# First-norm sums on transposed tokens, a value product with transposed output, and contiguous weight blocks in an eight-core decoder block

**Profile.** One profiled execution on the slowest core, in us unless ns is written; L12 is line 12 of the kernel. 1 busy time (PEld: TensorE's weight loads), 2 busy tenths in 40 slices (PEclk: granted clock), 3 DMA queues, 4 the chain that ended last, 5 costly groups with the idle time before them and its releaser, 6 DMA issues.

```text
span 267.5 us, 3147 instructions; the slowest of 8 cores (261.7 to 267.5 us)
## 1 busy us (share of the span) xinstructions
PE 250.5 (94%) x1160; PEld 202.4 (76%) x1160; DVE 215.7 (81%) x208; ACT 184.8 (69%) x200; POOL 15.0 (6%) x22
## 2 busy tenths in 40 slices
PE   6399989997999999999999999999999999999990
PEld 4278668775777888888888887788888888887780
DVE  3492546887657899999889987999999988889874
ACT  3354676967994986844987667698958577676913
POOL 0000070058100000000000000000000000000000
PEclk9669999997999999999999999999999999999997
DMA  5999999999973865577899999999999999999702
GB/s 109 257 359 311 310 326 343 348 331 345 345 282 153 314 240 184 228 300 307 278 300 338 328 345 333 349 344 344 343 343 333 354 331 330 327 326 332 230 0 80
DMA packets 13119, 78.12 MB, mean 292 GB/s; under 512 B 1456, under 2 KB 1712, under 8 KB 4400
## 3 DMA queue, kind: packets, MB, share of 16 engines
q1 hardware_dynamic: 12816, 77.59, 86.0%
q10 hardware_dynamic: 288, 0.34, 0.4%
HBM read 77.39 MB, written 0.52 MB: 291 GB/s over the span
## 4 chain that ended last, share of the span: by engine, by line
PE 74%; DMA 14%; ACT 3%; DVE 3%; POOL 2%; issue 2%; SPq 0%; DVEq 0%; ACTq 0%
PE proj_ps L362 36%; DMA w_raw<-in_w_stream 14%; PE sum_ps L382 10%; PE wide_ps L362 8%; PE sum_ps L362 8%; PE turn_ps L420 4%; PE wide_ps L382 4%; PE sum_ps L498 3%; ACT w_hi L646 2%; DVE w_lo L884 2%; PE wide_ps L477 2%; POOL q L314 1%; POOL rope_a L308 1%; DVE x L1174 0%; DVE k_twice L1154 0%
## 5 line engine op out<-in xcount | busy, mean ns | idle before, releaser
L884 DVE TENSOR_TENSOR w_lo<-w_raw,w_hi 128x2048 fp32r<-128x2048 f32 (+2 forms) x82 | 161.6, 2001 | 22.9 <-ACT w_hi L646 22.4
L646 ACT ACTIVATE w_hi<-w_raw 128x2048 fp32r<-128x2048 f32 (+1 forms) x80 | 135.2, 1719 | 37.6 <-DMA w_raw<-in_w_stream 32.8
L362 PE MATMUL proj_ps<-w_hi,a_hi 128*128 128x512 f32 x160 | 44.9, 403 | 1.0 <-ACT w_hi L646 1.0
L362 PE MATMUL proj_ps<-w_lo,a_hi 128*128 128x512 f32 x160 | 43.7, 395 | 0.6 <-DVE w_lo L884 0.6
L362 PE MATMUL proj_ps<-w_hi,a_lo 128*128 128x512 f32 x160 | 43.9, 397 | 0.0
L362 PEld LDWEIGHTS proj_ps<-w_lo,a_hi 128*128 128x128 f32 x160 | 30.1, 190 | 8.4 <-DVE w_lo L884 2.1
L362 PEld LDWEIGHTS proj_ps<-w_hi,a_lo 128*128 128x128 f32 x160 | 30.5, 191 | 6.9 <-DVE a_lo L896 0.2
L362 PEld LDWEIGHTS proj_ps<-w_hi,a_hi 128*128 128x128 f32 x160 | 29.0, 189 | 6.8 <-ACT w_hi L646 1.1
L382 PE MATMUL sum_ps<-w_hi,b_hi 128*128 128x512 f32 x44 | 17.2, 391 | 0.0
L382 PE MATMUL sum_ps<-w_hi,b_lo 128*128 128x512 f32 x44 | 17.1, 389 | 0.0
L382 PE MATMUL sum_ps<-w_lo,b_hi 128*128 128x512 f32 x44 | 12.2, 389 | 0.0
(11 more groups left out here) (159 smaller groups left out, 303.3 us busy)
## 6 DMA issues: line engine op xcount, KB each, us to landing
w_raw<-in_w_stream SPq DMA_DIRECT2D x68, 1024.0 KB, 14.5
w_raw<-in_w_stream SPq DMA_DIRECT2D x12, 256.0 KB, 9.7
h_f<-in_xt_own SPq DMA_DIRECT2D x2, 256.0 KB, 5.6
hp_f<-in_xt_prev SPq DMA_DIRECT2D x2, 256.0 KB, 9.0
x<-in_x_own SPq DMA_DIRECT2D x1, 512.0 KB, 18.1
x_prev<-in_x_prev SPq DMA_DIRECT2D x1, 512.0 KB, 19.2
u_t<-in_g_final SPq DMA_DIRECT2D x1, 512.0 KB, 12.2
out_tokens<-x SPq DMA_DIRECT2D x1, 256.0 KB, 2.5
```

What stands on the lines that cost most here:

```text
L362: last = nc.tensor.matmul(out, st[:, k, :], weights[meets_low][:, cols(k)], start=(k == 0 and j == 0), stop=(k == KT - 1 and j == len(pass ...
L646: nc.scalar.activation(w_hi[i % HI_SLOTS][:, part], w_raw[i % RAW_SLOTS][:, part], ACT.Copy).then_inc(w_hi_ready, step)
L884: V.tensor_tensor(lo, raw, hi.bitcast(F32), ALU.subtract).then_inc(w_lo_ready, end - first)
```

**Starting point.**

- time, three runs: 270.1, 272.7, 295.92 us; median 272.7
- profiled execution: 269.31 us, span 267.5 us on its slowest core (core 2); cores 261.7 to 267.5
- busy, core 2: TensorE 94%, VectorE 81%, ScalarE 69%, GpSimd 6%
- DMA: 78.12 MB, 86% of the 16 engines' span on the main queue
- DMA by stretch: 0 to 13 us 177 GB/s, 30 to 55 us 335, 75 to 97 us 220, 97 to 130 us 263, 130 to 200 us 338
- token transfers: x and x_prev 512 KB each, landing 18.1 and 19.2 us after their issue
- chain of work that ended last: TensorE 74%, DMA 14%, ScalarE 3%, VectorE 3%, GpSimd 2%

**Reference program.**

```
h = rms_norm(x, g_mix)                                   # [1024, 1024] tokens x features, fp32
cb, cc, cx, q, k, v, gate_c, gate_a = split(h @ w_in)    # widths 1024 x4, 256, 256, 1024, 1024
conv_out = (cb * causal_depthwise_conv(cc * cx, conv_w, 3 taps)) @ w_conv_out
q, k = partial_rotary(q), partial_rotary(k)              # 16 query heads, 4 key heads, head size 64
s = where(in_window_of_128, q k^T / 8, -1e30)            # own 128 tokens and the 128 before
probs = softmax([s, sink])[..., :-1]
attn_out = (probs @ v) @ w_attn_out
merged = sigmoid(gate_c) * conv_out + sigmoid(gate_a) * attn_out
x = x + merged @ w_o
h = rms_norm(x, g_ffn);  g, up = split(h @ w_gate_up)    # 2816 each
x = x + (silu(g) * up) @ w_down
out = rms_norm(x, g_final)
```

**Modification.**

- The first norm's squares are taken of the transposed tokens h_f and hp_f (without gain) by ScalarE; GpSimd adds 1024 columns down to 128 in three steps, and two small matmuls with a column of ones put both sums into wide_ps, from inside cc0. x_prev is no longer loaded, and x is loaded after gc0.
- The gained tokens go to buffers of their own (h_g, hp_g).
- The keys are turned once (4 transposes, two key heads in each), no longer doubled (8 transposes).
- VectorE multiplies the probabilities by the inverse denominator before they are turned; the value product has v as its stationary operand and the turned probabilities as the moving one, 256 columns wide, with the two key heads of a pair in the lower and the upper 64 partitions of the output. It comes out transposed in sum_ps, so the attention's result is neither multiplied on leaving PSUM nor turned. Query heads and rows of w_attn_out are reordered to match.
- The turns of the probabilities move into the middle of the projections.
- The warm-up is 34 matmuls, not 12.
- Each weight transfer and each half of the transposed tokens reads one contiguous block.

```diff
-WARM_UP = 12
+WARM_UP = 34
...
-                    sp.dma_start(w_raw[slot][:, part], w_stream[i][:, part]).then_inc(part_loaded(i, j)[0], 16)
+                    here = w_stream[i, P * part.start:P * part.stop].rearrange("(p n) -> p n", p=P)
+                    sp.dma_start(w_raw[slot][:, part], here).then_inc(part_loaded(i, j)[0], 16)
...
-                sp.dma_start(tiles(dst, half), src[:, cols(half)].rearrange("p (k t) -> p k t", t=P)
+                sp.dma_start(tiles(dst, half), src[half].rearrange("p (k t) -> p k t", t=P)
...
             sp.dma_start(table[:], table_d).then_inc(table_loaded, 16)
-            sp.dma_start(x[:], x_own_d).then_inc(x_loaded, 16)
-            sp.dma_start(x_prev[:], x_prev_d).then_inc(prev_loaded, 16)
             for i in range(2, CHUNKS):
                 load_weights(i)
+                if i == AT["gc0"]:
+                    sp.dma_start(x[:], x_own_d).then_inc(x_loaded, 16)
...
+            G.memset(ones[:], 1.0).then_inc(ones_ready, 1)
+            for which in range(2):
+                pool.wait_ge(first_squared, which + 1)
+                for n, width in enumerate((N, N // 2, N // 4)):
+                    if n:
+                        pool.wait_ge(square_sums, 3 * which + n)
+                    s = token_squares[which]
+                    G.tensor_tensor(s[:, 0:width], s[:, 0:width], s[:, width:2 * width], ALU.add
+                                    ).then_inc(square_sums, 1)
...
-                rope(k_twice[:, own, :, 0, :], own, n)
-                pool.wait_ge(rope_step, 4 * n + 4)
-                G.tensor_copy(k_twice[:, own, :, 1, :], k_twice[:, own, :, 0, :]).then_inc(k_ready, 1)
+                rope(k[:, own, :, :], own, n)
...
+            def sum_squares():
+                pe.wait_ge(ones_ready, 1)
+                pe.wait_ge(square_sums, 6)
+                for which in range(2):
+                    last = nc.tensor.matmul(wide_ps[:, which:which + 1], token_squares[which][:, 0:P], ones[:],
+                                            start=True, stop=True)
+                last.then_inc(mean_ready, 1)
+
+            k8("cc0", [own_bank("cc0"), halo_bank(0, (halo_ready, 2))], between=sum_squares)
...
             def turn_probs(g, free):
-                pe.wait_ge(exp_done, 5 * g + 4)
+                pe.wait_ge(probs_scaled, g + 1)
...
             def weigh_values(g):
                 pe.wait_ge(pt_ready, 2 * g + 2)
-                if g % 2:
-                    pe.wait_ge(attn_ready, g)
-                else:
+                if g % 2 == 0:
                     pe.wait_ge(*((halo_read, 4) if g == 0 else (halo_u, 2)))
-                for t in range(GROUP):
-                    out = sum_ps[:, (g * GROUP + t) * HEAD:(g * GROUP + t + 1) * HEAD]
-                    for own, pt in ((0, pt_prev), (1, pt_cur)):
-                        last = nc.tensor.matmul(out, pt[g % 2][:, t, :], v[:, own, g * HEAD:(g + 1) * HEAD],
+                for own, pt in ((0, pt_prev), (1, pt_cur)):
+                    for odd in range(2):
+                        kv_head = g // 2 * 2 + odd
+                        last = nc.tensor.matmul(sum_ps[odd * HEAD:(odd + 1) * HEAD, 2 * g * P:2 * (g + 1) * P],
+                                                v[:, own, kv_head * HEAD:(kv_head + 1) * HEAD],
+                                                pt[g % 2][:, 2 * odd:2 * odd + 2, :].rearrange("p t q -> p (t q)"),
                                                 start=(own == 0), stop=(own == 1))
...
-            turn_probs(0, (q_t_ready, 1))
             pe.wait_ge(q_read, 2)
-            k8("cx1", [own_bank("cx1"), halo_bank(3, (halo_u, 1))])
+            k8("cx1", [own_bank("cx1"), halo_bank(3, (halo_u, 1))], between=lambda: turn_probs(0, (q_t_ready, 1)))
...
-            def turn_attention():
-                for half in range(2):
-                    pe.wait_ge(attn_ready, 2 * half + 2)
-                    pe.wait_ge(y_ready, half + 1)
-                    turn(f"attn{half}", quarters(attn, half))
...
             split_h(0)
-            split_high(0, 0, 2)
+            split_high(0, 0, 1)
             split_h(1)
-            split_high(0, 2)
+            square_first(0, h_f)
+            split_high(0, 1)
             split_prev(0)
             split_prev(1)
+            square_first(1, hp_f)
...
-            act.wait_ge(x_loaded, 16)
-            nc.scalar.activation(first_square_out[:], x[:], ACT.Square, accum_out=ssq[:, 0:1]).then_inc(squared, 1)
-            act.wait_ge(prev_loaded, 16)
-            act.wait_ge(squared, 1)
-            nc.scalar.activation(first_square_out[:], x_prev[:], ACT.Square, accum_out=ssq[:, 1:2]).then_inc(squared, 1)
-            act.wait_ge(squared, 2)
+            act.wait_ge(mean_ready, 1)
             act.wait_ge(rms_ready, 1)
-            nc.scalar.activation(rms[:, 0:2], ssq[:, 0:2], ACT.Sqrt, scale=1.0 / D, bias=eps[:]).then_inc(rms_ready, 1)
+            nc.scalar.activation(rms[:, 0:2], wide_ps[:, 0:2], ACT.Sqrt, scale=1.0 / D, bias=eps[:]).then_inc(rms_ready, 1)
...
+                dve.wait_ge(inv_ready, g + 1)
+                s = scores[g % 2]
+                V.tensor_tensor(s[:], s[:], inv_denom[:, h].unsqueeze(2).to_broadcast([P, GROUP, P]), ALU.mult
+                                ).then_inc(probs_scaled, 1)
...
-            def leave_attention(g):
-                dve.wait_ge(pv_done, g + 1)
-                dve.wait_ge(inv_ready, g + 1)
-                c = slice(g * GROUP * HEAD, (g + 1) * GROUP * HEAD)
-                V.tensor_tensor(attn[:, c].rearrange("p (t d) -> p t d", d=HEAD),
-                                sum_ps[:, c].rearrange("p (t d) -> p t d", d=HEAD),
-                                inv_denom[:, head_cols(g)].unsqueeze(2).to_broadcast([P, GROUP, HEAD]), ALU.mult
-                                ).then_inc(attn_ready, 1)
```

More of the change, by code:

```diff
@@ L69 @@
 AHEAD = HI_SLOTS
-WARM_UP = 12
-TURNS = ["k0", "k1", "q0", "q1", "p0", "p1", "u0", "p2", "u1", "p3", "cb0",
-         "cb1", "attn0", "attn1", "merged0", "merged1", "x2_0", "x2_1"] + [f"act{p}" for p in range(PAIRS)]
+WARM_UP = 34
+TURNS = ["k", "q0", "q1", "p0", "u0", "p1", "p2", "u1", "p3", "cb0",
+         "cb1", "merged0", "merged1", "x2_0", "x2_1"] + [f"act{p}" for p in range(PAIRS)]
 TURN = {name: i + 1 for i, name in enumerate(TURNS)}
@@ L161, in block_kernel @@
         eps, first_mean = sb("eps", [P, 1]), sb("first_mean", [P, 1])
+        ones = sb("ones", [P, 1])
         ssq = sb("ssq", [P, 5])
@@ L252, in head_cols, with attn_t @@
             return slice(g * GROUP, (g + 1) * GROUP)
+        def attn_t(half):
+            return sum_ps[:, cols(half)].rearrange("p (t q) -> p t q", t=4)
         by_group = lambda ap: ap.rearrange("p (t w k) -> p t w k", t=GROUP, w=2)
@@ L442, in _ @@
             k8("kv", [(kv_ps[1], OWN, ()), (kv_ps[0], PREV, ())], ready=("h0", "prev0"), steps=KT)
[L443 removed]
+            def sum_squares():
[6 more added lines that the diff above has]
+            k8("cc0", [own_bank("cc0"), halo_bank(0, (halo_ready, 2))], between=sum_squares)
             pe.wait_ge(table_loaded, 16)
             pe.wait_ge(rstd_ready, 1)
[L447 removed]
+            nc.tensor.matmul(wide_ps[:, 2:3], halo_rows, rstd[:, 1:2], start=True, stop=True).then_inc(halo_rstd_done, 1)
             def turn_keys():
[L450 removed]
+                pe.wait_ge(rope_step, 8)
                 pe.wait_ge(first_table_loaded, 16)
[L452 to L454 removed]
+                turn("k", [k[:, own, 2 * c:2 * c + 2, :].rearrange("p g d -> p (g d)")
+                           for c in range(2) for own in range(2)])
             def turn_queries(half):
                 pe.wait_ge(rope_step, 4 * (3 + half))
[L459 removed]
+                if half:
+                    pe.wait_ge(k_t_ready, 1)
                 turn(f"q{half}", quarters(q, half))
@@ L473, in score @@
                     pe.wait_ge(scores_merged, g)
-                for t in range(GROUP):
[L475 to L479, removed]
+                for j in range(2):
+                    for odd in range(2):
+                        slot = 2 * odd + j
+                        rows = slice(odd * HEAD, (odd + 1) * HEAD)
+                        last = nc.tensor.matmul(wide_ps[:, slot * 2 * P:(slot + 1) * 2 * P],
+                                                q_t[rows, 2 * g + j, :],
+                                                k_t[rows, g // 2, :, :].rearrange("p a k -> p (a k)"),
+                                                start=True, stop=True)
                 last.then_inc(scores_done, 1)
             def turn_probs(g, free):
-                pe.wait_ge(exp_done, 5 * g + 4)
+                pe.wait_ge(probs_scaled, g + 1)
                 pe.wait_ge(*free)
@@ L655, in split_h @@
                 act.wait_ge(gained, half + 1)
-                copy(tiles(a_hi, half), tiles(h_f, half), split_hi)
+                copy(tiles(a_hi, half), tiles(h_g, half), split_hi)
             def split_prev(half):
```

(40 more changed lines are left out.)

98 lines of the change are left out of this document (47 added, 51 removed).

**Effect.** The kernel now needs 2.9% less time.

The changed kernel takes 263.97 us (median of four runs) against 272.28 us before. Some runs fall in a slower state, in which the cores of a die run at a lower clock, and every range, ratio and difference in this document leaves them out. The changed kernel then takes 263.3 to 264.1 us (median 263.9) and the kernel before 270.1 to 272.7 (median 271.9). The ratio of the two is 0.971, 95% interval 0.963 to 0.979: faster. On a second chip the kernel before took 265.7 to 266.6 us (median 266.2) and the changed one 261.1 to 262.1 (median 261.2): ratio 0.983, interval 0.978 to 0.988. The direction holds on both. The size is nearly 8 us on the first and 4.5 (by the ratio) to 5 us (by the medians) on the second, where the interval doesn't settle whether it is more than 2%.

A forecast was written before the change was run, and what follows sets the result against it. Three limits at once were claimed, naming TensorE (94% busy) and early weight transfers (about 335 GB/s). Terms 3 + 0.7 + 2.8 + 0.9 - 1 = 6.4 us, blocks 0.5; from about 271, forecast 264.5 us, range 259 to 269.5.

The forecast's parts named there:

- the layout: Weight and token transfers: contiguous blocks keep the row length per partition and were given 0.5 us.
- the token transfers: Ahead of the third weight chunk: two of 512 KB, 3.1 us at 335 GB/s; one goes, one moves later.
- the wait before the query turn: Before the query transposes: TensorE idled 2.2 us for the query rotation, late because ScalarE sat in a weight split.
- The start: Up to the first query transposes: 3 us less TensorE idle time, with clock and contiguous-block gains counted besides.
- the clock's 1.4: Behind the query-rotation idle: 12 matmuls took 4.33 us, later ones 2.97; part of 1.4 us may return, 0.7 counted.
- The longer warm-up: Before kv: keeps the clock high for its matmuls, but cc0 then waits for its weights anyway: 0.
- The attention: Value product 4 x 0.7 = 2.8 us less, eight transposes 0.9 us less, 1 us taken off for VectorE's scaling.
- On a stream that stays ordered as before to the end.: Weight stream to the kernel's end: order unchanged while the summed gain of 6.4 us is taken; no separate size.
- The other side: Sum of squares waits for GpSimd inside cc0, VectorE limits through attention, eating everything: 274 us; slower 0.07.

**Why the prediction was right, and where its steps missed.**

The forecast was 264.5 us from a start of 271, and 264.0 us was measured. (Its terms add up to 6.9 us, which gives 264.1 us; the stated total takes off only 6.5.) The total is right to 0.5 us, against the times that it started from. The mechanism is right in kind: TensorE's idle time near the start with the low clock behind it, and a cheaper attention. The step that failed is the split of the start's gain: the layout was mis-sized (0.5 us in the forecast, 1.2 to 1.9 us in the runs), the token transfers were taken for nearly the whole, and the wait before the query turn was put down to ScalarE alone.

**The main cause.** On the median core the changed kernel is 6.7 us ahead where attention ends and the feed-forward part begins. With the old attention put back, and the new start kept, it is 2.3 us behind the changed kernel there; so the attention gives 2.3 us and the start (sums, transfers, layout) about 4.3. The 4.3 us compares traces of two chips, though the changed kernel's own traces from both agree up to there within 0.1 us. The times of one chip say the same: there the new start with the old attention took 262.9 us, 3.3 us less than the kernel before (ratio 0.990, interval 0.985 to 0.994), and the changed kernel another 1.7 us less. What the start removes is TensorE's idle time, about 1 us between 20 and 55 us and most of it between 55 and 75 us, and the fall of the clock behind it. In the kernel before, TensorE idled 1.7 to 3.1 us in those 20 us on every core, before the first query turn or before the turn of the first probabilities. On six cores the granted clock then fell (0.91 or 0.92 over the 20 us), and on the slowest one 12 matmuls took 4.33 instead of 2.75 us. With the new start and the old attention TensorE was busy for all of these 20 us, at a clock of 1.00, on all eight cores. The Trainium skill describes this clock as a gate that follows how busy TensorE has just been (TensorE: Matmul & The Clock Gate, "Part 1: The HAM clock gate"); the traces agree on most cores, with the clock at 0.76 in the 7 us around that idle stretch on core 4 and at 1.00 in the changed kernel, but two cores of the kernel before idled 2.4 and 2.7 us and kept 1.00. On core 4, first before, then after (length, busy TensorE, weight loads, VectorE, ScalarE, GpSimd; clock, DMA):

```profile
55.00:62.00 7.00, 4.81 (x17) 3.71 (x16) 5.34 (x3) 5.00 (x4) 5.43 (x5) 0.76 0.98 334
```

```profile
55.00:62.00 7.00, 7.00 (x35) 5.31 (x34) 4.64 (x4) 4.84 (x4) 2.69 (x4) 1.00 1.00 338
```

**What the waits hung on.** The prediction says that the query rotation started late because ScalarE sat in a weight split. That is half of it. ScalarE's copy of the queries was done 3.2 to 3.7 us before TensorE needed them turned (4.7 us in the changed kernel), and GpSimd's rotation takes 1.9 us when nothing disturbs it, so by these numbers it would have been in time. It took 5.0 to 5.3 us on the four cores that waited and 3.1 us on the four that didn't, as two of its operations lasted until VectorE's weight subtraction beside them had ended (2.55 us in place of 0.46). The wait before the first probabilities is ScalarE's own: its exponentials stood behind a weight split that waited for its transfer (1.9 us on the core shown).

**The start, counted as 3 us plus 0.7 of the clock's 1.4, plus 0.5 for contiguous blocks: 4.2 us.** The sum is right and the shares are not. The 3 us were to be there at the first query transposes, where the median core was 2.2 us ahead; the rest came behind them, as the wait for the first probabilities, which five cores had, was not counted. The two 512 KB token transfers were seen as nearly the whole cause. With them put back at their old place attention ended 1.4 us later, with the whole old norm 1.7 us. The layout was given 0.5 us, and with strided rows put back attention ended 1.2 to 1.9 us later: the queue issues the first six weight transfers in 2.8 to 3.4 us instead of 3.5 to 6.2, so the first projection after kv begins 1.3 to 1.9 us sooner. The row that shows this (5.41 us for six issues) was in the timeline of the kernel before and wasn't used. But that projection begins no sooner in the changed kernel than in the kernel before (23.1 against 23.3 us): the layout pays for 1.3 to 1.8 us that the rest of the new start costs there, a cost that the prediction put at nothing. ScalarE's new squares stand in that stretch; that they are the cost is not shown. Neither part alone carries the 4.3 us: with the layout as the only change the kernel took about 1 us less, and TensorE still waited 1.9 us and more for the rotated queries on every core. Put back one at a time, the parts of the start and the attention add up to 4.9 to 5.9 of the 6.7 us; the rest is overlap between them, or isn't explained.

**The longer warm-up, counted as 0.** Right in size: with 12 warm-up matmuls kv begins 5.5 us sooner, the next projection at the same 23.3 us, and the time is the same within 0.5 us. The reason given, that this projection waits for its weights, is not what happens: TensorE has no idle time before it, and with 12 matmuls it loses the lead inside kv, with 2.3 to 4.4 us of idle time for split weights and a granted clock of 0.80 to 0.90.

**The attention, counted as 2.8 + 0.9 - 1 = 2.7 us.** Measured: 2.3 us. The value product fell from 1.73 to 1.01 us a group, close to the 1.06 us forecast from the score matmuls. The Trainium skill has a load of stationary columns last columns / 1.2 ns (TensorE: Matmul & The Clock Gate, "LDWEIGHTS (loading the stationary operand)"); an estimate by it for 16 loads of 128 columns is 1.71 us, and the trace has 1.73. That fits an old form bound by its loads and not by its 64 moving columns; no run changes one without the other. VectorE does become the limit in the attention, as the step said: TensorE waits 1.2 us for the last probabilities. The keys' turns, about 0.4 us, weren't counted, and 0.9 us of what TensorE saved weren't found again.

**"On a stream that stays ordered as before to the end."** The first profiles seemed to refute this: the feed-forward part took 100.8 us against 97.3, late weights being what ScalarE waited for. With half the bytes in its transfers it took 96.9 us, so the stream does set the excess. But the same program took 97.6 us there on a second chip, where the stream moved 341 GB/s in place of 335. Where two kernels ran on one chip, leads of 3.9 and 2.3 us at the end of attention were 4.1 and 2.2 us at the last matmul; one of 1.4 us, over the kernel with the token transfers put back, was 0.8. So the step held in the main within a chip, and what it lacked is that this part took 97 to 101 us, depending on the profile and most likely the chip. It isn't known that the two first profiles come from one chip.

**The size on other chips.** The forecast took one chip's 271 us for the start. On the second chip the kernel before took 266 us and the gain was 4.5 to 5 us (ratio 0.983), so a forecast from 271 us met the first chip's times partly by luck of the chip. The changed kernel's trace is the same there up to the end of attention; of the kernel before there is no trace from that chip, so what it did better is open. Part of it may be the slowest core, which sets the time: in the profile before, one core began its first projection after kv at 25.6 us, 2.3 us after the median core, and ended 3 us after it; in the changed kernel all cores begin it between 22.8 and 24.4 us.

**The other side** (the sums on GpSimd hold up TensorE inside the first projection after kv, VectorE eats the rest, 274 us) had a chance of 0.07 for slower. On the slowest core GpSimd's last sum was done at 24.95 us and TensorE's matmuls on the sums ran at 25.9, with no idle time before them, so nothing waited. VectorE took 1.2 us.

**What to carry to other kernels.**

Where three resources are each nearly full, a short wait on an in-order engine can cost more than its length, because TensorE's clock may fall after it: look for rows in which the same matmuls take longer right after an idle stretch, and count both. When a wait ends on GpSimd, compare the duration of its operations with the same ones elsewhere: here they stretched to the end of the VectorE operation beside them, and that, more than a late start, decided which cores waited. Read the queue's own rows at the start too: how long it takes to issue the first transfers is on the path to the first projections. Before a lead is carried to the end, ask which limit the untouched rest is close to: here 97 us of engine work stood beside a stream that made them 97 to 101 us in different profiles.

**What the runs showed of the hardware.**

- A GpSimd tensor operation and a VectorE subtraction did not run at full speed beside each other. The same 128x128 operation took 0.77 to 0.80 us, and 2.03 us when it began just after a 128x2048 subtraction of 2.29 us had; another took 0.46 us, and 2.4 to 2.6 us beside one. They ended about 0.3 us after the subtraction. Where the GpSimd operation of 0.46 us began first (54.40 us, the subtraction at 54.45), the subtraction took 2.56 us instead of 2.29.
- Issuing a transfer of 256 KB takes the queue longer when its source rows are strided (16 KB apart) than when they are one block: six took 3.5 to 6.2 us against 2.8 to 3.4, with the same row length in the destination. The rate of the stream later on was not changed by it: on the fourth chip the median core had 336 GB/s with strided rows and 337 with blocks between 150 and 230 us.
- An idle stretch of 1.2 us of TensorE left its clock at 1.00. Stretches of 1.7 to 3.0 us were mostly followed by a lower clock (on the cores shown 0.72 to 0.76 in the 6 to 7 us around them), and 12 matmuls then took 4.33 us instead of 2.75. But two cores of the kernel before, three of the kernel with the layout alone and one of the kernel with the token transfers put back kept 1.00 after stretches of 1.4 to 2.3 us.
- A matmul's cost fell far less than its moving columns: 16 of 64 columns took 1.73 us, 8 of 256 columns 1.01 us, and four transposes of 128 columns 0.44 us, which is 0.11, 0.13 and 0.11 us each, where 512 columns took 0.23.
- The same kernel differed by chip: the kernel before took 266 us on the second and 271 on the fourth, the changed one 261 on the second and 264 on the first, where the stream's rate in the last third was 2% lower.
